# Latent tiles ahead of the modulation weights, and the first modulation pieces as two-column products

**Trace summary.** How to read it: one execution, slowest core, us unless ns; L and a number is a source line. 1 busy time by engine, 2 the same in 40 slices (tenths; PEclk the granted TensorE clock), 3 DMA queues, 4 the chain that set the end, 5 groups by cost and what they waited for, 6 DMA issues and landing times.

```text
span 1301.1 us, 17555 instructions; the slowest of 8 cores (1292.8 to 1301.1 us)
## 1 busy us (share of the span) xinstructions
PE 1178.1 (91%) x5554; PEld 547.4 (42%) x5634; DVE 973.6 (75%) x789; ACT 683.8 (53%) x889; POOL 214.5 (16%) x372
## 2 busy tenths in 40 slices
PE   5889999899888877899998887999989999999997
PEld 1544444343334332344444443455534444444443
DVE  0479897468899987735555988997889999999222
ACT  1662334878899998113655776554554444443111
POOL 0121000000000000201113342221112233221000
PEclk9899999999999988899999997999989999999999
DMA  8957343635444342993435667896476777775231
GB/s 256 313 140 177 91 93 86 173 74 134 108 119 118 85 114 81 179 225 97 171 114 105 153 132 148 126 159 117 62 137 106 116 118 125 123 124 116 63 110 71
DMA packets 69128, 167.84 MB, mean 129 GB/s; under 512 B 13856, under 2 KB 15280, under 8 KB 66992
## 3 DMA queue, kind: packets, MB, share of 16 engines
q0 software_dynamic: 33152, 69.74, 34.5%
q1 hardware_dynamic: 28976, 95.40, 22.0%
q10 hardware_dynamic: 6912, 1.58, 0.6%
HBM read 166.42 MB, written 34.35 MB: 154 GB/s over the span
## 4 chain that ended last, share of the span: by engine, by line
PE 65%; ACT 11%; issue 7%; DMA 7%; DVE 6%; SPq 2%; POOL 1%; ACTq 0%; another core or an unknown queue 0%; DVEq 0%; POOLq 0%
PE psum L811 12%; PE psum L477 12%; PE psum L777 11%; PE psum L792 10%; DMA arena<-t1S 3%; PE psum L759 3%; PE psum L651 2%; PE psum L631 2%; PE psum L749 2%; PE psum L803 2%; PE psum L620 2%; PE psum L640 2%; DMA arena<-arena 2%; ACT arena L1041 2%; DMA arena<-xtok 1%
## 5 line engine op out<-in xcount | busy, mean ns | idle before, releaser
L1473 DVE SCALAR_TENSOR_TENSOR arena<-arena 128x1024 f32<-128x1024 f32 x322 | 394.6, 1279 | 21.5 <-DMA arena<-arena 9.5
L477 PE MATMUL psum<-arena 128*128 128x512 bf16 x1001 | 234.0, 384 | 8.8 <-ACT arena L1047 7.2
L792 PE MATMUL psum<-arena 128*128 128x512 bf16 x768 | 175.7, 382 | 14.5 <-DVE arena L1486 14.5
L777 PE MATMUL psum<-arena 128*128 128x512 bf16 x768 | 176.7, 384 | 7.1 <-ACT arena L1156 3.9
L811 PE MATMUL psum<-arena 128*128 128x512 bf16 x745 | 164.7, 379 | 2.2 <-DVE arena L1496 1.1
L477 PEld LDWEIGHTS psum<-arena 128*128 128x128 bf16 x1024 | 99.9, 99 | 128.4 <-issue 19.6
L792 PEld LDWEIGHTS psum<-arena 128*128 128x128 bf16 x768 | 74.0, 98 | 103.2 <-issue 19.5
L777 PEld LDWEIGHTS psum<-arena 128*128 128x128 bf16 x768 | 75.5, 100 | 99.0 <-issue 14.5
L811 PEld LDWEIGHTS psum<-arena 128*128 128x128 bf16 x768 | 75.1, 98 | 91.7 <-issue 1.3
L1153 ACT ACTIVATE arena<-psum 128x1024 f32<-128x1024 f32 x48 | 49.1, 1023 | 87.5 <-PE psum L777 53.8
L1024 ACT ACTIVATE arena<-psum,arena 128x1024 f32<-128x1024 f32 (+1 forms) x96 | 78.3, 916 | 6.4 <-DVE arena L1362 4.1
(11 more groups left out here) (137 smaller groups left out, 1681.5 us busy)
## 6 DMA issues: line engine op xcount, KB each, us to landing
arena<-wup POOLq DMA_DIRECT2D x96, 256.0 KB, 6.9
arena<-xtok SPq DMA_DIRECT2D x32, 512.0 KB, 17.7
arena<-arena POOLq DMA_DIRECT2D x30, 512.0 KB, 5.5
arena<-wmod SPq DMA_DIRECT2D x24, 512.0 KB, 12.6
arena<-win POOLq DMA_DIRECT2D x40, 256.0 KB, 5.7
gelS<-arena SPq DMA_DIRECT2D x8, 1024.0 KB, 7.5
arena<-wmodt SPq DMA_DIRECT2D x16, 512.0 KB, 5.7
arena<-gelS SPq DMA_DIRECT2D x8, 1024.0 KB, 5.2
```

The costliest lines, as they stand in the source:

```text
L477: i = e.matmul(out, wt[:, k * 128:(k + 1) * 128], src[:, k, :], start=k == 0, stop=k == 7)
L777: m = e.matmul(rows(out, 128), wgb[u % 3][:, k * 128:(k + 1) * 128], hf4[:, t0 + 4 * p:t0 + 4 * p + 4, k, :], start=k == 0, stop=k == 7)
L792: m = e.matmul(rows(out, 128), wub[u % 3][:, k * 128:(k + 1) * 128], hf4[:, t0 + 4 * p:t0 + 4 * p + 4, k, :], start=k == 0, stop=k == 7)
L1473: e.scalar_tensor_tensor(out=rows(sums_of(u), 64), in0=gp3s[u % 3][:, dy:dy + 16, dx:dx + 64], scalar=V("ffn_conv_w", t * 24 + j), in1=row ...
```

**Old kernel.**

| what | value |
|---|---|
| time, median of 3 runs | 1307.56 us (1303.83 to 1307.86) |
| the profiled execution's own time | 1302.64 us |
| its span on the slowest core | 1301.1 us (cores: 1292.8 to 1301.1) |
| PE busy, share of the span | 1178.1 us, 91% |
| DVE busy | 973.6 us, 75% |
| ACT busy | 683.8 us, 53% |
| mean granted TensorE clock of the cores | 0.972 to 0.981 |
| 10 to 50 us: share of time in which the DMA engines were busy | 0.98 to 1.02, at 324 to 344 GB/s |

**Reference program.**

```python
def modulation(cond, w_mod, b_mod):
    m = jax.nn.silu(cond) @ w_mod + b_mod        # w_mod: 1024 x 6144
    return jnp.split(m[..., None, :], N_MOD, axis=-1)

sh1_x, sc1_x, ga1_x, sh2_x, sc2_x, ga2_x = modulation(c, w_mod[i], b_mod[i])
sh1_c, sc1_c, ga1_c, sh2_c, sc2_c, ga2_c = modulation(c_ctx, w_mod[i], b_mod[i])

hc = rmsnorm(ctx, g_pre_mix[i]) * (1.0 + sc1_c) + sh1_c
parts_c, hf_c, hb_c = project_and_scan(hc, p, zeros_state, zeros_state)
hx = rmsnorm(x, g_pre_mix[i]) * (1.0 + sc1_x) + sh1_x     # x: 2048 tokens x 1024 a core
parts_x, hf_x, hb_x = project_and_scan(hx, p, hf_c[:, -1], hb_c[:, 0])
...
```

**Modification.** Order of the reads, form of the products.

- SyncE reads the four tiles of group 0 first, then the 16 modulation pieces, then the tiles of groups 1 to 4.
- TensorE transposes channel blocks 0 to 3 of group 0 before the modulation, and blocks 4 to 7 after it.
- A modulation piece now holds all 1024 inputs for 128 outputs; it is multiplied by `modulate`, eight products of a 128x128 weight block with two columns. `row_piece`, `row_in` and `columns` go for these 16 pieces (they stay for pieces 16 to 23).
- GpSimd's first weight load waits for piece 9, and the second and third are put one `norm` later.

```diff
-            def turn(g):
+            def turn(g, cs=N8):
...
-                for c in N8:
+                for c in cs:
...
+            e.wait_ge(*d_ident[0])
+            turn(0, R4)
             e.wait_ge(*s_silu[0])
             cols = hold(s_der["bc"], 6)
-            for q in R4:
-                out = hold(s_row[q], 4 + q % 2)
-                for i in range(4 * q, 4 * q + 4):
-                    e.wait_ge(*d_wm[i // 2].last)
-                    row_piece(i, wmb[i], out)
-                if q == 1:
-                    e.wait_ge(*d_ident[0])
-                if q:
-                    columns(q - 1, modrow[:, 512 * q - 512:512 * q], cols[:, 8 * q - 8:8 * q])
-            columns(3, modrow[:, 1536:2048], cols[:, 24:32])
-            turn(0)
+            for i in N16:
+                e.wait_ge(*d_wm[i // 2].last)
+                modulate(i, wmb[i], cols[:, 2 * i:2 * i + 2])
+            turn(0, range(4, 8))
             turn(1)
...
-            for q in range(3):
-                row_in(q)
             for t in range(4):
                 square(t)
-            row_in(3)
...
             normed(0)
-            e.wait_ge(pe_done, full["cols", 3])
+            e.wait_ge(pe_done, full["mod", 15])
...
             norm(0)
+            e.wait_ge(pe_done, full["mod", 9])
             load_win(0)
             norm(1)
+            norm(2)
             load_win(1)
-            norm(2)
+            norm(3)
             load_win(2)
-            norm(3)
             e.wait_ge(pe_done, full["h", 3, 7])
             load_win(3)
...
-            for i in N8:
+            load_xa(0)
+            for i in N16:
                 load_wm(i)
-            for i in range(8, 16):
-                load_wm(i)
-            for g in range(5):
+            for g in range(1, 5):
                 load_xa(g)
...
-                elif i == 16:
-                    e.wait_ge(pe_done, full["cols", 3])
...
-    wmod_h = np.ascontiguousarray(wm[:, 0:3072].reshape(4, 2, 128, 6, 512).transpose(3, 0, 2, 1, 4).reshape(24, 128, 1024))
+    wmod_r = wm[:, 2048:3072].reshape(4, 2, 128, 2, 512).transpose(3, 0, 2, 1, 4).reshape(8, 128, 1024)
+    wmod_h = np.ascontiguousarray(np.concatenate([_wtile(wm[:, 0:2048], 8, 16), wmod_r], axis=0))
```

More of the change, by code:

```diff
@@ L391, in build_program @@
         s_xnc = count("s_xnc", R2)
-        s_row = count("s_row", range(6))
+        s_row = count("s_row", (4, 5))
         s_modA = count("s_modA", [*NCH, "ga2"])
@@ L905, in row_in @@
                     e.wait_ge(pe_done, full["cols", q - 1])
-                dst, b = (modrow[:, 512 * q:512 * q + 512], 4 + q % 2) if q < 4 else (sgA, mod_bank[q])
-                e.activation(out=dst[0:2], in_=ps[b][0:2, 0:512], func=AF.Identity).then_inc(*s_row.tick(q))
+                e.activation(out=sgA[0:2], in_=ps[mod_bank[q]][0:2, 0:512], func=AF.Identity).then_inc(*s_row.tick(q))
             def mod_in(q):
```

**Outcome.** Slower: a run takes 2.2% more time than it did.

| | before | after |
|---|---|---|
| time, median | 1305.95 us (1303.83 to 1307.86, 4 runs) | 1336.63 us (1334.30 to 1336.94, 4 runs) |
| ratio to before | | 1.0225, 95% interval 1.0207 to 1.0243 |
| span of the profiled execution, slowest core | 1301.1 us | 1335.1 us |
| first product of the block of 16 pieces | 13.65 us | 27.48 us |
| end of that block | 46.8 us | 79.0 us |

The kernel became 30.7 us slower, and the dense projections start 30.2 us later. What comes behind them for the most part only shifts: on the mean of the eight cores the dense projections start 30.5 us later and the span is 32.9 us longer.

What follows compares the result with a forecast made beforehand. TensorE bounds most of the span, but reads set the pace in the first 77 us; columns 4.8 us earlier bring the dense projections about 2.2 us forward: 1307.6 - 2.2 = 1305.4 us, range 1299.5 to 1311.5.

Steps and rivals of the forecast that it cites:

- Step 1: Modulation block on TensorE: each of the 16 pieces costs 1.84 / 2 = 0.92 us, less than its landing.
- Step 2: Modulation block on TensorE: the two-column products run at full clock, the rate behind the 0.92 us a piece.
- Step 3: First 77 us: reads set the pace; products end near 43.5 us, scale columns stand near 44.5 instead of 49.3.
- Step 4: After the columns: tiles 6 and 7 still land at 49.4 us; of 4.8 us, dense projections gain about 2.2.
- The way to a slower kernel that the forecast named: Modulation block: clock stays at 0.50, 128 products end near 55 us, VectorE's chain starts 6 us late, time 1312 us.

**Why the change was slower, and why the forecast missed it.**

**Measured.** 1336.6 us against 1306.0 us, 2.25% slower. The forecast was 1305.4 us (1299.5 to 1311.5), with half of the chances on no difference and 0.19 on slower.

**Main cause.** The scale and shift columns, for which everything after the first tiles waits, stand at 79.5 us instead of 49.1 us, and the time follows them almost microsecond for microsecond. In the new form the 16 modulation pieces are 256 two-column records, each with its own load of a 128x128 f32 weight block. They kept TensorE busy without a gap for 51.5 us on the slowest core, where the row products and their turns into columns had taken 33.1 us. And the block starts at 27.5 us instead of 13.7, since the tiles of group 0 are now read and transposed first. The two-column products in the old order of reads and transposes (with GpSimd's later weight loads kept) cost 19.7 us; the new order with the old row products cost 10.5 us; their sum, 30.2 us, is the 30.7 us of the change within the intervals. With half of the products left out the changed kernel took 1309.7 us: 27.3 us of products fewer (54.6 to 27.3 us on the same core), 26.9 us of time fewer.

**Step 1: a piece would cost TensorE 0.92 us. Wrong, by a factor of two in the count.** The forecast derived it from a timeline row of a later stage, 16 records of this form in 1.84 us, taken as two pieces. They are the eight products of one piece: an f32 product shows as two records. The other f32 row products say the same: the page of the kernel before counts 96 records of them for 24 pieces of two products. One piece is 1.84 us at that rate, and 16 are 29.4 us. That exceeds the 1.6 us or so in which the reads bring a piece (512 KB at 320 to 340 GB/s), so the products could not hide behind the reads. The count alone would have turned the forecast, even at the full clock: 27.5 + 29.4 = 57 us for the end of the block, against 46.8.

**Step 2: the products would run at the full clock. Wrong.** The row that the price was taken from came from a stage full of 512-column products with the granted clock at 1.00. Behind 16 f32 transposes, the narrow products ran at the full clock for a few microseconds (0.11 us a record from 28 to 31 us) and then at 0.50, which is 1.2 GHz, to the end (142 records from 34 to 64 us, 0.21 us each), although TensorE was never idle. On three of the eight cores they ran at the half rate from their first record, and the block took 54.6 us. Of the 51.5 us, about 51.5 - 29.4 = 22 us are thus the clock's. The Trainium skill (TensorE: Matmul & The Clock Gate, Part 1) says that the clock is throttled by default and that activity lifts it. This trace differs: an engine that the profile shows 100% busy fell to half and stayed there, and the measurement decides. Two runs with extra wide f32 products show that the clock is what stretches the records. With one of 256 columns after every four narrow products the clock fell to half and stayed there, and the time rose to 1369.3 us. With one of 512 after every two it was at 1.00 to the end of the block, and the narrow records started 0.11 to 0.13 us apart instead of 0.21, though the added work made the kernel slower, 1380.0 us. What in the narrow products lets the clock fall, the two columns or the loads of 128, no run takes apart. The f32 type alone it is not: in the kernel before the f32 row products of 512 columns start 0.85 us apart at first and from 17 us on 0.43 us, at the full rate.

**Step 3: the reads set the pace, so the pieces end shortly after the last of them lands, earlier than before by their new place in the queue. Wrong, and visible in the trace of before.** There TensorE was busy without a gap from 13.65 to 46.8 us: what ended the block was its start plus its work, not the last landing. The start moved from 13.7 to 27.5 us, behind four tiles, their squares and scaling, and 16 transposes (24.05 to 27.7 us). With the row products in the new order the block was about as long as before (32.0 us) and ended 12.5 us later. One gain of the new order is real but small: before, VectorE was busy with scaling group 0 until 48.8 us and took up the finished columns 2 us late, and in the new order it waited for them. So the columns stood 10.7 us later and not 12.5. In the changed kernel the reads were through by 70 us and TensorE worked on pieces until 79.

**Step 4: what is gained at the columns is mostly lost later, because tiles 6 and 7 keep their place. The landing was right (49.1 us against 49.4), and the rest was never put to the test, because the columns came later and not earlier.** In the direction that was measured, tiles that land well ahead of the columns bought nothing. From the scale columns to the dense projections it takes 28.2 us before (49.1 to 77.3) and 28.0 us after (79.5 to 107.5), although in the second case tiles 6 and 7 had landed 30 us before the columns stood. This stretch is a chain of turn, shift and scale, and `normed` for one group after another, in the engines' own order: ScalarE takes the squares of group 2 only after its share of group 0's hidden tiles. A delay of the columns goes through one to one (30.4 us at the columns, 30.2 us at the dense projections). What earlier columns would give, no run shows.

**The way to a slower kernel that the forecast named.** It had the right mechanism, narrow products at a granted clock of 0.50, and put the time at 1312 us with a block of 29 us. It had the same count error, since 128 products at up to 0.23 us were really 256 records at 0.21 us. Its end of the block, 55 us, was measured at 79 us.

**The weight load.** A narrow record with its load of a 128x128 f32 block comes every 0.11 us at the full clock and every 0.21 us at the half clock, and the weight-load side of TensorE is busy without a gap in both (3.00 of 3.0 us and 30.0 of 30 us). So this form pays for a load of 128 columns to stream 2; the row form loads 2 columns and streams 512. The Trainium skill (TensorE: Matmul & The Clock Gate, LDWEIGHTS) puts a weight load at its columns divided by 1.2, in nanoseconds, 107 for 128 columns. This trace agrees with that at the full clock and not at the half clock.

**What to carry to other kernels.**

Before a duration is taken from a row, tie its record count to the source: loops times calls, and see whether a call is one record or two. A product that loads 128 columns of f32 weights to stream two cost 0.11 us a record at the full clock and 0.21 us at half, and a row of them left TensorE at half its clock although it was fully busy; price it at both rates. Before reads are reordered, ask whether the engine behind them is waiting or already busy without a gap: if it is busy, its end is its start plus its work, and what goes ahead of it in the queue is paid nearly in full (here a start 13.7 us later cost 10.5 us of time).

**What the runs showed that was not expected.**

- Half a clock without any idle time: 48 us of gapless narrow products at a granted clock of 0.50 (core 0, 31 to 79 us).
- The granted clock in the records is not always what the engine runs at. On core 4 of the changed kernel it reads 1.00 through the whole block, and yet the block takes 54.6 us there (as on cores 5 and 7), against 51.5 to 51.7 us on the others; this is its timeline, and its window of PE:

```profile
24.85 54.61 PE L507 MATMUL psum<-arena 128*128 128x2 f32 x256
```

```profile
40.00:50.00 10.00, 10.00 (x48) 1.00 1.00 328
```

  48 records in 10 us are the 0.21 us of the half rate. Such a core shows 1.00 from the start of the span, while the engine still does nothing. Core 0 does the same before its first change of clock: its 16 transposes from 24.05 us take 3.65 us at a shown 1.00, and the 16 from 80.80 us take the same 3.65 us at 0.50:

```profile
80.80:84.40 3.60, 3.60 (x16) 0.50 0.00 0
```

  The spacing of equal records tells the rate better.
- Changing between narrow and wide f32 products costs about 0.18 us for each round of two narrow products and one wide one at the full clock: 11.6 us over 64 rounds. Between the last narrow record and the wide one 0.18 us pass instead of 0.11, and behind the wide one 0.52 us instead of 0.43.
